# Output product of a hybrid layer with the tokens as stationary operand and 512 weight columns moving

### What is the reference?

```python
def merge_heads(o_r, g_r, o_a, g_a, ret_g, w_out):
    r = head_group_norm(o_r, ret_g).reshape(b, t, D_RET) * jax.nn.silu(g_r)
    a = o_a * jax.nn.silu(g_a)
    return jnp.concatenate([r, a], axis=-1) @ w_out        # (tokens, 2048) @ (2048, 2048)

hp = hp + merge_heads(...)          # 512 prompt tokens
hs = hs + merge_heads(...)          # 8 sample tokens
y_prompt = rmsnorm(hp, final_norm_g)
y_sample = rmsnorm(hs, final_norm_g)
```

### What does the change do?

The output product is stored the other way round. A 128x128 tile of token features (Hh or Hl) is stationary, and 512 weight columns move; a chunk is now 4 feature tiles x 512 columns (same 1 MB, same buffers), and a bank holds 128 tokens x 512 output columns, which VectorE adds to Y directly. The 8 sample tokens leave the three-part product: their unsplit activations (8 columns) are stationary and the unsplit weights move, the four feature tiles of a chunk in four column groups of the array into bank 7. After four chunks ScalarE copies bank 7 out, and one product with a 0/1 matrix adds the four groups up. The last two chunks are taken tile of tokens by tile of tokens, and normalisation and stores follow each tile.

```diff
-LASTC = DM - 256
+LASTC = DM - 512
+K_FIRST = (8, 12, 0, 4)
+SAMPLES_AFTER = {2: 3, 3: 2}
@@ SyncE, weights of the output product
+                if n >= NB_IN:
+                    q = 2 * (n - NB_IN) + a
+                    k, c = K_FIRST[q % 4], 512 * (q // 4)
+                    if q >= 2:
+                        sp.wait_ge(ys_used, q - 1)
+                    sp.dma_start(wide(Wraw, a), wov[:, k:k + 4, c:c + 512]).then_inc(w_in_sem[a], 16)
+                    return
@@ SyncE, stores
-            for i, c, by_act, by_dve in ((0, whole, 2, 1), (1, whole, 2, 3), (3, left, 2, 4), (2, left, 3, 4), (2, right, 4, 5),
-                                         (3, right, 4, 7)):
+            for i, c, by_act, by_dve in ((0, whole, 1, 1), (1, whole, 2, 2), (2, whole, 3, 3), (3, left, 4, 3), (3, right, 4, 4)):
@@ ScalarE
-            hi(NB_IN + 1, 0)
-            evacuate(NB_IN)
-            hi(NB_IN + 1, 1)
...
+            for m in range(3):
+                high_of_chunk(4 * m + 4)
+                sample_parts(m)
+                y_squares(m, range(4))
+                high_of_chunk(4 * m + 5)
+                y_squares(m, (QT,))
+                high_of_chunk(4 * m + 6)
+                high_of_chunk(4 * m + 7)
+            sample_parts(3)
+            y_squares(3, (0, 1))
...
+            y_scale(0, slice(0, LASTC))
+            y_scale(1, slice(0, LASTC))
+            y_squares(3, (QT, 2))
+            act.wait_ge(y_rs, 2)
+            y_scale(2, slice(0, LASTC))
+            y_squares(3, (3,))
+            act.wait_ge(y_rs, 3)
+            y_scale(3, slice(0, LASTC // 2))
@@ VectorE
+            def add_rows(m, which):
+                for i in which:
+                    dve.wait_ge(y_mm, 4 * m + i + 1)
+                    r = Y[:, i, 512 * m:512 * m + 512]
+                    v_.tensor_tensor(r, r, bank[i][:, :], ALU.add).then_inc(y_add, 1)
...
+            add_rows(3, (0, 1))
+            add_samples(3)
+            dve.wait_ge(y_sq, 17)
+            y_rsqrt(0, 2)
+            last_block(0).then_inc(fin_dve, 1)
+            last_block(1).then_inc(fin_dve, 1)
+            add_rows(3, (2,))
+            dve.wait_ge(y_sq, 19)
+            y_rsqrt(2, 3)
+            last_block(2).then_inc(fin_dve, 1)
+            add_rows(3, (3,))
+            dve.wait_ge(y_sq, 20)
+            y_rsqrt(3, 5)
@@ TensorE
-            def turn_y(k, which=range(3), step=None):
...
-            chunk(NB_IN, 0, {1: lambda: outputs(NH - 1), 3: lambda: turn_outputs(NH - 1)})
...
+            def rows_part(q, i, first=False):
+                m, c, a, n = q // 4, q % 4, q % 2, NB_IN + q // 2
+                if c == 0:
+                    pe.wait_ge(y_add, 4 * (m - 1) + i + 1) if m else pe.wait_ge(acc_free, 4 * NB_IN + i - 3)
+                for kk in range(4):
...
+                    k = K_FIRST[c] + kk
+                    mm(bank[i][:, :], Hh[:, k, tok(i)], wide(Wh, a)[:, kk, :], start=(c == 0 and kk == 0), stop=False)
+                    mm(bank[i][:, :], Hl[:, k, tok(i)], wide(Wh, a)[:, kk, :], start=False, stop=False)
+                if first:
+                    pe.wait_ge(w_lo, 2 * n + a + 1)
+                for kk in range(4):
+                    last = mm(bank[i][:, :], Hh[:, K_FIRST[c] + kk, tok(i)], wide(Wl, a)[:, kk, :], start=False,
+                              stop=(c == 3 and kk == 3))
+            def samples_part(q):
...
+                for j in range(4):
+                    last = mm(bank[7][32 * j:32 * j + NS, :], mix[:, K_FIRST[c] + j, T:NT], wide(Wraw, a)[:, j, :],
+                              start=(c == 0), stop=(c == 3), tile_position=(0, 32 * j))
+                last.then_inc(ys_used, 1)
+            def sample_rows(m):
...
+                mm(bank[6][0:NS, :], ones8[:, :], sparts[:, :], start=True, stop=True).then_inc(ys_mm, 1)
+            for q in range(14):
...
+                    last = rows_part(q, i, i == 0)
+                    if i == SAMPLES_AFTER.get(q, 0):
+                        samples_part(q)
...
+            rows_part(14, 0, True)
+            samples_part(14)
+            rows_part(14, 1)
+            pe.wait_ge(w_hi, 2 * n + 2)
+            samples_part(15)
+            rows_part(15, 0, True)
+            rows_part(15, 1)
+            sample_rows(3)
+            rows_part(14, 2)
+            rows_part(15, 2)
+            rows_part(14, 3)
+            rows_part(15, 3)
```

More of the change, by code:

```diff
@@ L217, in build @@
         gfb, o = place("gfb", [P, DM], F32, o)
+        ones8, o = place("ones8", [P, NS], F32, o)
+        sparts, o = place("sparts", [P, 512], F32, o)
         row_table = nc.dram_tensor("row_table", (NS * SEC * SELS, 1), F32).ap()
         tabv = row_table.rearrange("(b s r) o -> s b (r o)", b=NS, s=SEC)
-        yT = mix[:, 0:2, :]
         W0h = nc.alloc_sbuf_tensor_at("W0h", [P, KT, P + 2 * NIH], F32R, offset=mix_at)
@@ L276, in build @@
         so_mm = sem("so_mm"); so_acc = sem("so_acc"); so_tr = sem("so_tr"); so_mix = sem("so_mix")
-        pads_zero = sem("pads_zero"); kp_done = sem("k_pad_done"); vp_done = sem("v_pad_done"); qz_done = sem("q_windows_done"); vs_ev = sem("vs_ev"); m_hi = sem("m_hi"); ms_hi = sem("m_samples_hi"); ms_lo = sem("m_samples_lo"); m_lo = sem("m_lo_even"); m_lo2 = sem("m_lo_odd")
+        pads_zero = sem("pads_zero"); kp_done = sem("k_pad_done"); vp_done = sem("v_pad_done"); qz_done = sem("q_windows_done"); vs_ev = sem("vs_ev"); m_hi = sem("m_hi"); m_lo = sem("m_lo_even"); m_lo2 = sem("m_lo_odd")
         y_res = sem("y_res"); y_tr = sem("y_tr"); y_add = sem("y_add"); y_sq = sem("y_sq"); y_gain = sem("y_gain"); y_rs = sem("y_rs"); y_mean = sem("y_mean")
+        y_mm = sem("output_tiles_mm"); o_used = sem("output_chunks_used"); ys_used = sem("sample_products_of_chunk"); ys_zero = sem("sample_bank_zeroed"); ys_part = sem("sample_parts_out"); ys_mm = sem("sample_rows_mm"); ys_add = sem("sample_rows_added"); ones8_set = sem("sample_sum_matrix_set")
         fin_act = sem("fin_act"); fin_dve = sem("fin_dve")
@@ L302, in pieces, with wide @@
             return [(0, 256 * (n - NB_IN), 256)]
+        def wide(W, a):
+            return W[:, a, :, :].rearrange("p (k two) c -> p k (two c)", two=2)
         class Step:
@@ L371, in weights @@
                     sp.wait_ge(w_lo, v(2, a - 1))
-                src = wiv if n < NB_IN else wov
+                if n >= NB_IN:
[5 more added lines that the diff above has]
+                    return
+                src = wiv
                 k0 = ktile(n, a, 0)
@@ L479, in _ @@
             sp.dma_start(gfb[:, :], final_norm_g.partition_broadcast(P)).then_inc(y_res, 16)
-            weight_loop(NB_IN + 2, NB)
-            left, right, whole = slice(0, DM // 2), slice(DM // 2, DM), slice(0, DM)
-            for i, c, by_act, by_dve in ((0, whole, 2, 1), (1, whole, 2, 3), (3, left, 2, 4), (2, left, 3, 4), (2, right, 4, 5),
-                                         (3, right, 4, 7)):
+            for n in range(NB_IN + 2, NB):
+                weights(n, 0)
+                weights(n, 1)
+            whole, left, right = slice(0, DM), slice(0, LASTC // 2), slice(LASTC // 2, DM)
+            for i, c, by_act, by_dve in ((0, whole, 1, 1), (1, whole, 2, 2), (2, whole, 3, 3), (3, left, 4, 3), (3, right, 4, 4)):
                 sp.wait_ge(fin_act, by_act)
@@ L487, in _ @@
                 store(y_prompt[0, P * i:P * i + P, c], Y[:, i, c])
-            sp.wait_ge(fin_dve, 8)
             sp.wait_ge(fin_act, 5)
+            sp.wait_ge(fin_dve, 5)
             store(y_sample.rearrange("b o m -> (b o) m"), Ys[:, :])
@@ L523, in index_queries @@
                                          bank[2 * t][:, 0:NLATE].unsqueeze(1), ACT.Copy).then_inc(acc_free, 2)
[L525 to L533, removed]
             def evacuate(n, which=range(4)):
@@ L584, in evacuate @@
                             ins = nc.scalar.activation(mix[:, h, s], src, ACT.Silu)
[L585 to L588, removed]
                     ins.then_inc(acc_free, 1)
@@ L784, in mix_high @@
                 nc.scalar.activation(Hh[:, k, 0:T], mix[:, k, 0:T], ACT.Copy).then_inc(m_hi, 1)
-            def samples_high(k0):
-                nc.scalar.activation(Hh[:, k0:k0 + KC, T:NT], mix[:, k0:k0 + KC, T:NT], ACT.Copy).then_inc(ms_hi, 1)
             act.wait_ge(st_out, 64)
@@ L835, in _ @@
                 hi(n + 2, 1)
-            act.wait_ge(so_mix, 2)
-            samples_high(KC)
             for k in range(4):
@@ L845, in _, with y_squares @@
             mix_high(KC - 1)
[L846 to L851, removed]
+            def y_squares(m, which):
+                c = slice(512 * m, 512 * m + 512)
                 for i in which:
+                    if i < QT:
+                        act.wait_ge(y_add, 4 * m + i + 1)
+                    else:
+                        act.wait_ge(ys_add, m + 1)
@@ L853, in y_squares @@
                     r = rows(i)
[L854 to L863, removed]
@@ L865, in _, with sample_parts @@
-            hi(NB_IN + 1, 0)
```

(181 more changed lines are left out.)

### Where does the old version spend its time?

The page is one execution under the profiler, slowest core; times in us unless marked ns, Lnnn a source line. Parts: engine busy times, 40 slices in busy tenths (PEclk is TensorE's granted clock), DMA queues, the critical chain, the costliest instruction groups (busy, mean ns, idle before and its releaser), DMA issues.

```text
span 1185.4 us, 21915 instructions
## 1 busy us (share of the span) xinstructions
PE 1165.2 (98%) x9159; PEld 1108.1 (93%) x9159; DVE 617.6 (52%) x1182; ACT 449.1 (38%) x791; POOL 572.4 (48%) x276
## 2 busy tenths in 40 slices
PE   8999999999999999999999999999999999999995
PEld 6999996559999999999999999999999999999995
DVE  6500006999999975999998215344252543010014
ACT  5323236773223343333333324342524353232332
POOL 2445545331434333333536468586847385455451
PEclk9999999999999999999999999999999999999998
DMA  8234346561242222233342435364444427423213
GB/s 288 73 116 142 106 139 233 189 221 37 72 143 72 71 74 76 83 85 79 91 110 72 109 95 153 86 162 115 129 120 133 127 72 251 126 73 99 78 35 144
DMA packets 153399, 138.64 MB, mean 117 GB/s; under 512 B 4709, under 2 KB 145365, under 8 KB 151893
## 3 DMA queue, kind: packets, MB, share of 16 engines
q1 hardware_dynamic: 145222, 110.98, 31.4%
q0 software_dynamic: 6976, 22.03, 5.6%
q10 hardware_dynamic: 1120, 4.46, 1.0%
HBM read 127.08 MB, written 10.34 MB: 116 GB/s over the span
## 4 chain that ended last, share of the span: by engine, by line
PE 94%; DVE 3%; ACT 1%; DMA 0%; issue 0%; POOL 0%; DVEq 0%
PE bank L1551 26%; PE bank L1552 26%; PE bank L1556 25%; PE bank L1573 6%; PE bank L1687 3%; PE bank L1811 2%; PE bank L1793 1%; PE bank L1720 1%; DVE XT L1093 1%; PE bank L1730 1%; PE bank L1966 1%; PE bank L1961 1%; PE bank L1835 1%; DMA XT<-in_x_prompt 0%; DVE Hl L1100 0%
## 5 line engine op out<-in xcount | busy, mean ns | idle before, releaser
L1551 PE MATMUL bank<-Hh,Wh 128*128 128x264 f32 (+2 forms) x2432 | 631.7, 292 | 0.0
L1552 PE MATMUL bank<-Hl,Wh 128*128 128x264 f32 (+2 forms) x2432 | 623.0, 289 | 0.0
L896 POOL TENSOR_TENSOR Wl<-Wraw,Wh 128x2048 fp32r<-128x2048 f32 x84 | 386.8, 4606 | 443.4 <-ACT Wh L516 433.0
L1551 PEld LDWEIGHTS bank<-Hh,Wh 128*128 128x128 f32 x2432 | 458.0, 188 | 5.6 <-issue 3.8
L1552 PEld LDWEIGHTS bank<-Hl,Wh 128*128 128x128 f32 x2432 | 457.9, 188 | 2.3 <-issue 1.9
L1556 PE MATMUL bank<-Hh,Wl 128*128 128x264 f32 (+2 forms) x2432 | 355.9, 289 | 0.0
L1556 PEld LDWEIGHTS bank<-Hh,Wl 128*128 128x128 f32 x2432 | 324.2, 188 | 0.0
L516 ACT ACTIVATE Wh<-Wraw 128x2048 fp32r<-128x2048 f32 x83 | 158.5, 1912 | 358.1 <-PE bank L1556 357.9
L1484 DVE TENSOR_TENSOR Y<-Y,bank 128x512 f32 (+1 forms) x16 | 10.4, 684 | 159.9 <-PE bank L1573 159.9
L1153 DVE COPY QS<-mix 128x128 f32<-128x128 f32 x1 | 0.3, 277 | 138.1 <-ACT mix L547 138.1
L951 POOL DMA_INDIRECT kx<-in_cache_kidx,pidx x32 | 30.3, 946 | 33.2 <-PE bank L1573 27.4
(11 more groups left out here) (281 smaller groups left out, 1204.3 us busy)
## 6 DMA issues: line engine op xcount, KB each, us to landing
Wraw<-in_w_in SPq DMA_DIRECT2D x36, 1024.0 KB, 5.2
Wraw<-in_w_in SPq DMA_DIRECT2D x64, 512.0 KB, 5.2
Wraw<-in_w_out SPq DMA_DIRECT2D x16, 1024.0 KB, 5.5
XT<-in_x_prompt ACTq DMA_DIRECT2D x4, 1024.0 KB, 8.7
sp__103<-in_state_ret SPq DMA_DIRECT2D x8, 512.0 KB, 4.2
out<-sp__103 SPq DMA_DIRECT2D x8, 512.0 KB, 5.5
Y<-in_x_prompt SPq DMA_DIRECT2D x1, 4096.0 KB
out<-Y SPq DMA_DIRECT2D x2, 1024.0 KB
```

The source lines that it names most:

```text
L896: nc.gpsimd.tensor_tensor(Wl[:, a, :, :], Wraw[:, a, :, :], Wh[:, a, :, :].bitcast(F32), ALU.subtract).then_inc(w_lo, 1)
L1551: mm(bank[i][:, 0:w], wh, Hh[:, kk, s], start=(a == 0 and k == 0), stop=False)
L1552: mm(bank[i][:, 0:w], wh, Hl[:, kk, s], start=False, stop=False)
```

### How long did it take before?

| | |
|---|---|
| time, median of 3 | 1187.31 us (1187.23 to 1187.77) |
| the profiled execution | 1187.28 us |
| its span | 1185.4 us |
| PE busy | 1165.2 us (98%), 9159 matmuls |
| DVE, ACT, POOL busy | 617.6 (52%), 449.1 (38%), 572.4 us (48%) |
| granted clock | 0.995 |
| chain that ended last | PE 94%, DVE 3%, ACT 1% |

### What was predicted before the run?

The prediction took TensorE to bound the output stage: 2.7 us more work there and 3.4 us less tail sum to -0.7 us, giving 1186.6 us, range 1182.0 to 1192.5.

### What happened to the run time?

About level: a run takes 0.37% more time than it did.

The changed kernel takes 1191.69 us (median, 1191.52 to 1192.19) against 1187.31 us: ratio 1.0037, 95% interval 1.0028 to 1.0047, so 4.4 us slower. The forecast was 1186.6 us and no change that can be told; the time lies inside the range, on the side that was called the less likely one.

The account below looks back on a forecast made before the run.

Parts of the forecast that it names:

- the side that was called the less likely one: Whole kernel: slower by over 0.2%, chance 0.27, against 0.35 for faster by over 0.2% and 0.38 for within 0.2%.
- That TensorE bounds the stage: Output stage: TensorE's blocks follow without a gap, 24.17 us each; the other engines and weight loads were not waited for.
- The pace of a wide product: Output stage, prompt products: 768 products of 512 columns at 0.229 us each, 175.9 us in all.
- The cost of a set of sample products: Output stage, sample tokens: sixteen new sets of four products at 1.00 us each, 16.0 us in all.
- The tail: From the last product to the span's end: 10.9 us instead of 14.3 us, 3.4 us less.
- The sum and the chances: Whole kernel: 2.7 - 3.4 = -0.7 us; chances 0.35 faster by over 0.2%, 0.38 within 0.2%, 0.27 slower by over 0.2%.
- its way to end slower: Output stage: wide products at 0.232 us and 0.2 us more per prompt/sample switch, 2.3 + 3.2 us more, 1192.1 us.
- The case for ending faster: Output stage and tail: excess per wide product stays at 12 ns and tail falls to 10 us, near 1183.5 us.

### Why was the prediction wrong?

**The main cause.** The kernel became 4.4 us slower because the sample tokens, which before the change were 8 more columns in products that ran anyway, became TensorE work of their own that costs more than the turning that the change removes. TensorE is the bound of the stage (it waits 0.6 us there in all, 0.5 before the change). The ledger of its 8.2 us more: the sixteen sets of sample products (four products of 512 columns each) cost 16 x 1.18 = 18.9 us and the four summing products 3.6 us, 22.5 us; the waits add 0.1. Against that stand the turns that lay ahead of the last product, seven blocks' (7.6 us) and four more of the last block's ten, 0.4 us at the same pace:

```profile
1164.69 0.60 PE L1573 MATMUL bank<-ident,mix 128*128 128x128 f32 x4
```

and the prompt products themselves: 1,536 at 0.120 us were 184.6 us, 768 at 0.2325 us are 178.6, 6.0 us less. Of these, 3.6 us come from the greater width (the kernel took that much longer with the wide products cut in two again), which leaves 2.4 us for the sample columns that they no longer carry. 22.6 - 14.0 = 8.6 us, 8.2 measured. Behind the last product 4.2 us are won. With the sample sets alone left out the kernel took 1176.5 us, 15.2 us less than with them and 10.8 us less than before the change: the rest of the change, taken together, is a gain.

**That TensorE bounds the stage: right.** It waits 0.6 us in some 205, and taking sample work from it shortened the kernel.

**The pace of a wide product: the step that failed, with the next one.** From products of 260 and 392 columns (0.120 and 0.179 us, 12 and 15 ns above 2.4 columns per ns) the forecast drew two lines to 512 columns, 0.227 us by a constant excess and 0.232 us by the straight line, and took 0.229 us between them. It is 0.2325 us, the straight line: 768 x 3.5 ns = 2.7 us more than reckoned. Two points that differ by more than their reading error already said that the excess grows with the width, and a mean of the two lines gave half of that away. The page "TensorE: Matmul & The Clock Gate" of the Trainium skill (section "Back-to-back issue gap") gives 518 cycles, about 216 ns, as the gap of a single matmul of 512 columns, and about 131 ns for each in a stream of weight loads and matmuls; this trace, which is such a stream, has 232.5 ns on four-byte values and 226 ns on two-byte values, and here the measurement decides.

**The cost of a set of sample products: the other step that failed.** The forecast read it as 1.00 us from a set of the same kind in the product on the index keys, from its start (219.06) to the start of the turns behind it. It costs 1.18 us, 16 x 0.18 = 2.9 us more in all. The streaming was right: four groups side by side, 0.82 us of it gone when 8 columns moved instead of 512. What was missed lies at the change from full-array products to column groups and back: a start-to-start distance to the next row leaves part of it in the rows on both sides. In the changed kernel that distance is 0.97 us, and the wide products ahead of the set and behind it lose 0.09 and 0.11 us. The trace of the kernel before shows the same for the set that the forecast used. The next such set starts here, with 16 turns between:

```profile
221.96 1.07 PE L1720 MATMUL bank<-mix,QS 128*32 128x512 f32 x8
```

221.96 - 219.06 = 2.90 us, less 16 turns at the 0.109 us of the output stage's turns (1.09 us for ten), leaves 1.16 us. With 8 columns moving a set still took 0.36 us. The page "TensorEngine Tiling (Array Packing)" of the Trainium skill (section "Key Properties") says that changing the tiling mode drains the engine; the 0.36 us agree with that in kind, though they hold the loads too.

**The tail: right in mechanism, 0.8 us too small.** The forecast was 3.4 us less, from no evacuation, no turn and only one tile of tokens behind the last product; it is 4.2 us. Evacuation and turns gave 1.1 us, not 1.5: the add of the last tile came 1.18 us behind the last product and comes 0.04 us behind it now. Behind the last scalings it is 2.5 us less. Nearly all of the 4.2 us hangs on TensorE's order in the last two chunks: with them in the usual order, and the other engines left as they are, the tail was 14.2 us, that of the kernel before, and the kernel took 1195.9 us.

**The sum and the chances.** Forecast 2.7 - 3.4 = -0.7 us; measured from the start of the stage to the end 8.2 - 4.2 = +4.0 us. The 5.5 us by which the forecast of TensorE was short are the two steps above (2.7 + 2.9). Two smaller slips nearly cancel: it left out the four turns of the last block that lay ahead of the last product (0.4 us, which the change removes too), and it put the changed kernel's waits at nothing (0.6 us). Both steps went in the direction that the prediction had named as its way to end slower, with 1192.1 us for it. What was wrong was to treat that case as one at the edge: both of its terms were in the rows of the kernel before, the straight line in two paces and the 1.16 us in two successive sets, so they were not two chances that had to fall together. (The case for ending faster, an excess of 12 ns and a tail of 10 us, gives 768 x 3.7 ns + 0.9 = 3.7 us less by its own terms, 1182.9 us and not 1183.5.)

**What was ruled out.** Contention for memory doesn't set the pace of the wide products. Stretches of twelve of them, with the busy time of TensorE, its loads, VectorE, ScalarE and GpSimd, the granted clock, the DMA share and GB/s:

```profile
1051.14:1053.93 2.79, 2.79 (x14) 2.25 (x12) 0.00 (x0) 0.00 (x0) 0.00 (x0) 1.00 0.00 0
1174.29:1177.07 2.78, 2.78 (x14) 2.26 (x13) 1.62 (x7) 1.57 (x5) 0.00 (x0) 1.00 0.98 404
```

Each stretch is one part, start to start: with all else idle it takes 2.79 us, with the DMA at 404 GB/s and two engines at work 2.78 us, both at the full granted clock.

### What carries over to other kernels?

A few rows that ride along as extra columns of a product that runs anyway are nearly free (about 2.4 us here); taken out into products of their own they pay the full streaming of the other operand again, here in unsplit float32 at 1.6 ns a column for four products side by side (0.82 us for 504), and a change to column groups and back each time (22.5 us here with the summing). Price such a split by its own rows, from the start of the part before to the start of the part behind, before counting what it makes possible. And where two rows at different sizes disagree with a constant excess, go by the line through them, not by a middle.

### What did the runs show of the hardware?

- A product of four-byte values with 128x128 stationary costs 0.119 us at 256 moving columns, 0.179 at 392 and 0.2325 at 512: about 5 ns and 0.444 ns a column, where 2.4 GHz would be 0.417. Doubling the width from 256 to 512 saves only 2%. With two-byte values through the same addresses 512 columns cost 0.226 us.
- Four float32 products of 512 columns in four column groups stream in about 0.82 us together, plus 0.36 us of loads and change-over. Beside wide products on two-byte values the same set costs 1.10 us instead of 1.18.
- A float32 product with an 8-column stationary operand costs 1.13 us alone between full-array products and 0.81 us right behind a set of column groups.
